# The shift by one token in time mixing: transfers on ScalarE's queue in place of products on TensorE

### What is the reference?

```python
def rwkv7_time_mix(z_b, mu, ...):
    z_prev = jnp.pad(z_b[:, :-1], ((0, 0), (1, 0), (0, 0)))   # token t gets token t - 1, token 0 gets zero
    z = z_b + (z_prev - z_b) * mu
    r, k, v, wd, ad, gd = split_cols(z, B_SIZES)
    w_logit = -jax.nn.softplus(-(w0 + jnp.tanh(wd) @ w_up)...) - 0.5
    a = jax.nn.sigmoid(a0 + ad @ a_up)
    g = jax.nn.sigmoid(gd) @ g_up
    ...
```

### What was edited?

The constants `shift` and `carry` and the four calls of `pe_rw_shift` in each layer go. In their place ScalarE issues transfers on its own queue, from `z1` into `rw_zm`, each right after the copy of the columns that it needs: 127 rows of 512 float32 moved down by one partition, and for the second token tile one row more, from the last partition of the first tile to partition 0. VectorE sets row 0 of the first token tile to zero ahead of the mix, and its first mixing step reads `rw_zm` in place of PSUM.

```diff
-    one["shift"] = (t == s + 1)
-    one["carry"] = (s == P - 1) & (t == 0)
...
-    def pe_rw_shift(l, i, c):
-        pe.part("rw")
-        b, at = 2 + (2 * c + i) % 3, slice(512 * c, 512 * c + 512)
-        pe.wait_ge(f"mix{l}.z{1 + c}1")
-        if (c, i) == (1, 1):
-            pe.wait_ge(f"rw.step{l}00")
-        mm(ps[:, b, :], C("shift"), z1[:, i, at], True, i == 0)
+    def act_rw_shift(l, i, c):
+
+        at = slice(512 * c, 512 * c + 512)
+        act.wait_ge(f"mix{l}.z{1 + c}{i}", f"rw.zero{l}")
         if i:
-            mm(ps[:, b, :], C("carry"), z1[:, i - 1, at], False, True)
-        pe.then_inc(f"rw.shift{l}{c}{i}")
+            act.load(rw_zm[0:1, i, at], z1[P - 1:P, i - 1, at], f"shift{c}{i}", f"rw.carry{l}{c}")
+        act.load(rw_zm[1:P, i, at], z1[0:P - 1, i, at], f"shift{c}{i}", f"rw.shift{l}{c}{i}")
+
+    def dve_rw_zero(l):
+        dve.part("rw")
+        dve(V.memset, rw_zm[0:1, 0, :], 0.0).then_inc(f"rw.zero{l}")
 
     def dve_rw_mix(l, i, c):
         dve.part("rw")
-        b, at = 2 + (2 * c + i) % 3, slice(512 * c, 512 * c + 512)
+        at = slice(512 * c, 512 * c + 512)
         o = rw_zm[:, i, at]
         dve.wait_ge(f"rw.shift{l}{c}{i}", f"rows{l}")
-        dve(V.tensor_tensor, o, ps[:, b, :], z1[:, i, at], ALU.subtract).then_inc(f"rw.step{l}{c}{i}")
+        dve(V.tensor_tensor, o, o, z1[:, i, at], ALU.subtract)
         dve(V.tensor_tensor, o, o, r1("mu")[:, at], ALU.mult)
         dve(V.tensor_tensor, o, o, z1[:, i, at], ALU.add).then_inc(f"rw.mixed{l}{c}{i}")
...
         win(2, 0)
-        pe_rw_shift(l, 0, 0)
-        pe_rw_shift(l, 1, 0)
         win(2, 1)
         win(3, 0)
-        pe_rw_shift(l, 0, 1)
-        pe_rw_shift(l, 1, 1)
         win(3, 1)
...
         for t in range(4):
-            z(t, 0)
-            z(t, 1)
+            for i in range(NT):
+                z(t, i)
+                if t in (1, 2):
+                    act_rw_shift(l, i, t - 1)
...
+        dve_rw_zero(l)
         for c in range(2):
             for i in range(NT):
                 dve_rw_mix(l, i, c)
```

### What did one profiled run look like?

How to read it: one execution, slowest core, us unless ns; L and a number is a source line. 1 busy time by engine, 2 the same in 40 slices (tenths; PEclk the granted TensorE clock), 3 DMA queues, 4 the chain that set the end, 5 groups by cost and what they waited for, 6 DMA issues and landing times.

```text
span 2511.3 us, 35417 instructions
## 1 busy us (share of the span) xinstructions
PE 2338.5 (93%) x15533; PEld 1588.8 (63%) x15533; DVE 777.9 (31%) x1511; ACT 365.3 (15%) x746; POOL 0.2 (0%) x4
## 2 busy tenths in 40 slices
PE   8887899999987799999999999988889999989998
PEld 5686577766677576655545546455657776656775
DVE  2546346512545420011010010013734652641001
ACT  2411200011421210000000101013220001221001
POOL 0000000000000000000000000000000000000000
PEclk9976899999977799999999999998889999979999
DMA  5210398504210189989989989613229840308410
GB/s 216 84 51 1 119 427 328 193 1 164 94 51 1 71 336 405 394 347 392 410 350 418 425 334 361 262 70 147 107 108 419 323 190 26 109 35 354 154 54 17
DMA packets 55167, 524.08 MB, mean 209 GB/s; under 512 B 6368, under 2 KB 6880, under 8 KB 16864
## 3 DMA queue, kind: packets, MB, share of 16 engines
q1 hardware_dynamic: 45792, 471.43, 46.5%
q10 hardware_dynamic: 9216, 50.34, 5.3%
HBM read 520.69 MB, written 1.05 MB: 208 GB/s over the span
## 4 chain that ended last, share of the span: by engine, by line
PE 86%; DVE 11%; ACT 1%; issue 1%; DMA 0%; DVEq 0%; SPq 0%; ACTq 0%
PE ps L89 86%; DVE ring L89 6%; DVE stat L89 1%; DVE transposed L89 1%; DVE natural L89 1%; DVE gates L89 1%; ACT ring L89 0%; DVE residual L89 0%; DMA ring<-in_moe 0%; ACT z L89 0%; ACT L89 0%; ACT stat L89 0%; DMA constants<-in_const 0%; ACT transposed L89 0%; DVE z L89 0%
## 5 line engine op out<-in xcount | busy, mean ns | idle before, releaser
L89 PE MATMUL ps<-ring 128*32 128x256 f32 (+9 forms) x7636 | 587.5, 345 | 14.9 <-DVE ring L89 5.3
L89 PEld LDWEIGHTS ps<-ring 128*32 128x32 f32 (+4 forms) x7636 | 409.3, 129 | 188.3 <-issue 63.5
L89 PE MATMUL ps<-transposed,ring 128*128 128x256 f32 x2112 | 466.4, 379 | 5.2 <-issue 2.3
L89 PE MATMUL ps<-ring,transposed 128*128 128x384 f32 (+4 forms) x1408 | 470.6, 493 | 0.1
L89 PE MATMUL ps<-ring,z 128*32 128x512 f32 (+2 forms) x1936 | 459.1, 594 | 0.6 <-issue 0.3
L89 PEld LDWEIGHTS ps<-transposed,ring 128*128 128x128 f32 x2112 | 401.0, 190 | 85.8 <-issue 31.2
L89 PEld LDWEIGHTS ps<-ring,transposed 128*128 128x128 f32 x1408 | 266.6, 194 | 188.6 <-issue 65.4
L89 DVE TENSOR_TENSOR z<-z,ps 128x256 f32<-128x256 f32 (+3 forms) x146 | 58.7, 402 | 885.4 <-ACT z L89 855.3
L89 PEld LDWEIGHTS ps<-ring,z 128*32 128x32 f32 (+2 forms) x1936 | 169.4, 139 | 213.1 <-issue 203.7
L89 ACT ACTIVATE z<-ps 128x256 f32<-128x256 f32 (+2 forms) x151 | 56.2, 372 | 943.5 <-PE ps L89 933.6
L89 ACT COPY z<-ps 128x384 f32<-128x384 f32 (+6 forms) x166 | 67.9, 409 | 699.0 <-PE ps L89 697.4
(11 more groups left out here) (129 smaller groups left out, 1147.3 us busy)
## 6 DMA issues: line engine op xcount, KB each, us to landing
ring<-in_moe SPq DMA_DIRECT2D x88, 2048.0 KB, 12.0
ring<-in_ffn SPq DMA_DIRECT2D x66, 1536.0 KB, 15.3
ring<-in_moe SPq DMA_DIRECT2D x88, 1024.0 KB, 10.4
ring<-in_w_in SPq DMA_DIRECT2D x26, 1536.0 KB, 6.8
z<-in_ada ACTq DMA_DIRECT2D x48, 768.0 KB, 6.9
ring<-in_w_out SPq DMA_DIRECT2D x12, 1536.0 KB, 6.3
natural<-in_ada ACTq DMA_DIRECT2D x16, 768.0 KB, 8.1
ring<-in_ple_gate SPq DMA_DIRECT2D x4, 1536.0 KB, 6.5
```

The source lines that it names most:

```text
L89: self.ins = None if self.book.counting else op(*args, **kw)
```

### How long did it take before?

| what | value |
|---|---|
| time, median of 3 runs | 2509.83 us (2509.53 to 2512.68) |
| the profiled execution's own time | 2512.97 us |
| its span | 2511.3 us |
| TensorE (PE) products busy | 2338.5 us, 93% of the span |
| VectorE (DVE) busy | 777.9 us, 31% |
| ScalarE (ACT) busy | 365.3 us, 15% |
| chain of waits that ended last, by engine | PE 86%, DVE 11%, ACT 1% |
| one VectorE step on 128x512 of the mix | 0.69 us |
| time mixing's projections, first / second layer begin at | 13 / 586 us |

### What did the forecast say?

TensorE was taken to set the time: without the shift products 10.3 us leave, 2499.5 us taken alone. Transfers queued on one DMA engine delay each layer 22.3 us, saving included; two layers add 44.6 us, giving 2555 us, range 2530 to 2580.

### Did it help?

Slower: a run takes 2.3% more time than it did.

With the transfers the kernel takes 2569.16 us (median of 4 runs, 2567.26 to 2570.69), against 2511.26 us for the kernel before in the same comparison: a ratio of 1.0226, 95% interval 1.0207 to 1.0245. That is 57.9 us slower; the forecast was 2555 us, 45 us slower. The profiled execution took 2567.26 us, its span is 2565.7 us, 54.4 us longer than the span before.

The account below looks back on a forecast made before the run.

Parts of the forecast that it names:

- One engine carries 127 rows: Shift transfers: 127 rows can't be dealt equally to 2 to 16 engines, so one carries each 260 KB transfer in 9.7 us.
- The strongest way to the other side: Shift transfers spread over 16 engines, land in about 4 us, hidden by later tiles' copies: 2499.5 us; chance of faster 0.13.
- The sum: Each layer's transfers: 39.0 us queued, 11.0 us weights, 3.1 us start and landing; TensorE's transposes 22.3 us later.
- The last landing: First layer's fourth transfer: first issued at 29.25 us, all queued on one engine, so the last lands at about 82.4 us.
- the weights' part: On the transfers' engine: its sixteenth of three weight tiles, 3 x 3.7 = 11.0 us per layer.
- start and landing: Shift transfers: start and landing cost about 3.1 us, estimated from the weight tiles' landing.
- the range: Whole kernel, 2530 to 2580 us: holds weights not delaying shifts, a slower engine for 2 KB rows or lower clock after the stall.
- ScalarE waits in order: At the low-rank activations: ScalarE's later copies and the projections behind them stand too; 22.3 us later per layer in all.
- Removing the four pairs of shift products: TensorE between input projections: two pairs in each of two layers, 2.58 us each, 10.3 us saved; alone 2499.5 us.

### Why the kernel became slower, and where the prediction held

The main cause: each shift was one transfer of 127 rows, and one of the 16 DMA engines carried it alone, at 24 to 26 GB/s, 10.2 us each. The four transfers of a layer, together with that engine's share of the weight tiles, ended at 85.1 us in the first layer, and TensorE's transposes behind the mix began at 89.7 us in place of 64.6. With the same bytes cut into 126 rows and 1 row the kernel took 2495.7 us, against 2569.2 with 127 rows and 2509.5 before; with 122 and 5 rows, which kept two engines busy, 2521.8 us.

- *One engine carries 127 rows, since they can't be dealt in equal shares.* Held. The busy share of the DMA engines was 0.06 to 0.07 while a transfer ran alone, 0.12 with 122 rows, and up to 0.76 over a us with 126 rows. The Trainium skill ("DMA: Bandwidth & Descriptors", section "Why a DMA increments its semaphore by 16 and not by 1") says that the number of engines is the largest up to 16 that divides the slowest dimension (other than 1) of both sides, and gives 1 for 127 partitions; by its rule 122 rows get 2. The shares measured here agree with it.
- *The strongest way to the other side: the transfers spread over 16 engines and are hidden, 2499.5 us.* It didn't happen with 127 rows, but the kernel with 126 rows shows that its price was about right (2495.7 us).
- *The sum: four transfers at 9.7 us, 11.0 us of weight tiles on the same engine, 3.1 us to start and land, so TensorE's transposes begin 22.3 us later in each layer.* The mechanism held, but the size was too small: 27.1 and 27.6 us were measured. Of the first layer's 27.1, 25.1 are the transposes' start at 89.70 us, where 86.9 was forecast. The last landing came 2.7 us later than forecast: at 10.2 us in place of 9.7 four transfers are about 2 us more, and the rest lies in the weights' part and in start and landing. The weights' part was near: the second and the third landing came 4.3 and 3.9 us later than a transfer alone takes, where 3.7 us a tile were put. The other 2.0 us come after the stall and were only allowed for in the range: TensorE stood idle for 17 us, the granted clock between 80 and 85 us was 0.50, the lower of its two levels (1.2 of 2.4 GHz), and after the stall the transposes took 1.11 us in place of 0.60 and the next projection 6.78 in place of 5.33.
- *ScalarE waits in order at the low-rank activations, so its later copies and the projections behind them stand too.* Incomplete: it was held earlier. Issuing the third transfer took 13.60 us, and the fourth with the one row ahead of it 11.45, so its copies of the projection's column tiles 2 and 3 came late and TensorE waited for them (4.40 and 3.68 us in the first layer). That cost nothing at the end: with the second half's transfers issued behind those copies, the copies came on time and the kernel still took 2566.1 us, as the last transfer released VectorE 56.6 us after the first was issued, where it had been 56.1.
- *Removing the four pairs of shift products from TensorE gives 10.3 us.* Too small against what was measured, but the runs' scatter is of the same size. With the shift left out altogether the kernel took 2490.0 us, 11 to 24 us less than before. In the profiles the projections give the 5.2 us a layer as forecast. Most of the rest lies in the stage behind, in which the change does nothing. The same work, from the low-rank products to the transposes of the mixed output in the first layer, is shown below for the kernel before and then for the kernel with 126 rows:

```profile
70.17:267.26 197.09, 158.40 (x967) 138.24 (x966) 112.86 (x193) 48.13 (x75) 0.00 (x0) 0.76 0.11 38
```

```profile
64.08:255.47 191.39, 151.72 (x968) 131.49 (x966) 112.91 (x193) 48.13 (x75) 0.00 (x0) 0.79 0.11 40
```

The granted clock there was 0.79 in place of 0.76, and VectorE's and ScalarE's busy times are the same to 0.1 us. This difference isn't tied to the products: in one execution of the kernel with 122 and 5 rows, which has none either, the same stage took 191.2 us at 0.79 in the first layer and 197.0 us at 0.77 in the second. Why the clock comes out higher or lower stays open: no run here holds it fixed. Runs that agree in their mean granted clock (0.940 to 0.941) can be compared: the kernel before has spans of 2505.5 to 2505.7 us there (3 runs), the kernel with 126 rows 2489.3 to 2497.4 us (5 runs), which is 8 to 16 us less and holds the 10.3. The kernel with the transfers of 127 rows took 197.15 us for that stage at 0.76, so the loss measured there doesn't hang on it.

### What carries over to other kernels?

Before a product is replaced by a transfer, count how many DMA engines will carry the transfer, not only its bytes: a row count that can't be dealt out, such as a tile less one row, can put all of it on one engine, and splitting off the odd row turned a loss of 58 us into a gain of 12 to 14. In the profile such a transfer shows as a DMA busy share near one sixteenth and landings that follow each other, here 10.2 us apart, and 14 us where a weight tile shared the engine. When several engines stand, look for the wait that ends last: issuing two transfers later, so that ScalarE's copies came on time, moved TensorE's idle time together but didn't shorten it.

### What did the runs show that was not expected?

- ScalarE was held while it issued the later transfers of 127 rows: in the first layer the first issue took 1.21 us and the next two together 1.26 us, but the one behind them, issued with earlier transfers still under way, 13.60 us. With 126 or 122 rows two or three transfers took 1.4 to 2.4 us together, although with 122 rows, too, the first was still under way when the third was issued (38.91 us; it released VectorE at 42.12). What holds ScalarE isn't shown.
- The stage behind the shift, from the low-rank products to the transposes of the mixed output, is full of waits and took 191.2 to 197.2 us for the same work, at granted clocks of 0.79 to 0.76, in one execution even both. The kernel before, without any edit, ran from 2500.76 to 2514.57 us in ten runs, so a gain of 10 us needs many runs to be sized.
